# An eight-core encoder layer: the order of all five engines' lists, two more slots for the first split weights, and new buffer addresses

## What was changed

The lists of calls on SyncE, GpSimd, TensorE, ScalarE and VectorE and the order of `T_TABLE` are permuted; nearly every call is in both versions once. Blocks 2 and 3 of the split weights go to two new slots, `first_hi` and `first_lo`, and so the hi part of a block waits for the sum two blocks back only from the seventh on; the new slots share addresses with what segments 1 and 2 write, which therefore waits for the first four sums. All addresses in `AT` are new.

```diff
+        w_first = [sb(f"first_{part}", [P, WR, D], F32R) for part in ("hi", "lo")]
-        def slot(u_):
-            return SPLIT_AT[u_] % WR
+        def w_part(part, u_):
+            n = SPLIT_AT[u_]
+            return (w_first if WR <= n < 2 * WR else w)[part][:, n % WR]
...
# ScalarE, w_high
-                if n >= WR:
-                    act.wait_ge(summed, LAST_G[SPLIT[n - WR]] + 1)
-                act.activation(w[0][:, n % WR], wraw[:, u_ % RAW], ACT.Copy).then_inc(w_hi, 1)
+                if n >= 2 * WR:
+                    act.wait_ge(summed, LAST_G[SPLIT[n - (2 if n < 3 * WR else 1) * WR]] + 1)
+                act.activation(w_part(0, u_), wraw[:, u_ % RAW], ACT.Copy).then_inc(w_hi, 1)
# ScalarE, x_high, and VectorE, x_low
+                if s_:
+                    act.wait_ge(summed, 2 * WR)
...
# TensorE, around the prompt's output projection
+            project(28, 1)
...
+            project(29, 0)
             weigh(1)
-            project(26, 0)
-            project(27, 0)
-            project(26, 1)
-            project(27, 1)
+            weigh(0)
             dt_by_token(2)
-            project(28, 0)
-            project(29, 0)
-            project(28, 1)
+            project_out_prompt(1)
+            project_out_prompt(0)
+            project(29, 1)
+            add_partial(0)
+            add_partial(1)
             dt_sums_rest()
-            project(29, 1)
             project(30, 0)
-            project_out_prompt(0)
-            project_out_prompt(1)
-            add_partial(0)
-            turn_rest("B", 0, 0)
-            add_partial(1)
-            turn_rest("B", 0, 1)
+            project(30, 1)
+            turn_h_prompt()
...
# TensorE, the sample's attention and its output projection
+            project(46, 1)
+            score(5)
+            weigh(2)
+            weigh(3)
+            score(6)
...
+            score(9)
+            project_out(0)
+            turn(6)
...
+            spread_prompt(4)
+            project_out_early(1)
             weigh(9)
+            spread_prompt(5)
+            project_out_early(0)
             project_out(3)
+            spread_prompt(6)
             turn_h(0)
             turn_h(1)
             query(0)
-            spread_prompt(5)
             query(1)
             peer_score(NP)
-            spread_prompt(6)
             spread_prompt(7)
...
# VectorE, the sample's attention and state-space norm
-            invert(4)
-            y_norm("s")
...
+            take(5)
+            take(7)
+            take(6)
+            invert(9)
+            y_norm("s")
+            prompt_weights(1)
```

More of the change, by code:

```diff
@@ L211 @@
[L211 to L215, removed]
@@ new lines @@
+    "h1_lo": 143072, "h2_hi": 203936, "h2_lo": 125920, "rstd": 195744, "wraw": 158176, "w_hi": 98400, "w_lo": 109536,
[3 rows of a table added]
+    "adt": 176480, "dbias": 220992, "alog": 166368, "btw": 77056, "dt_raw": 223712, "dt_u": 224128, "dt_t": 220576,
+    "dt_t2": 224672, "dt_s": 76576, "dt_prod": 220480, "adt_btw": 76992, "far": 77792, "wst": 191712, "dirw": 77376,
+    "grow": 81792, "ms": 172896, "mp": 214368, "drow": 201184, "nrow": 140704, "btok1": 125920, "btok2": 34976,
+    "xw1": 172192, "xw2": 50816, "state1": 212320, "state2": 167680, "gate_s": 32928, "gate_p": 72128,
@@ L514, in _ @@
             w_use(0)
+            x_piece(0, 0)
+            load(stack[:], pick_of, stack_in)
             load(ncol[:], norm_col, norm_in)
-            x_piece(0, 0)
+            x_piece(0, 1)
             w_use(1)
-            x_piece(0, 1)
             x_piece(0, 2)
-            x_piece(0, 3)
-            x_piece(0, 4)
-            load(taps[:], conv_w, consts_in)
             load(drow[:], rows_bcast(d_row, SSD_W), drow_in)
             load(dbias[:], dt_bias, dt_in)
-            load(cm[:], consts, cm_in)
-            load(cbias[:], conv_b, consts_in)
[L527 to L538, removed]
+            x_piece(0, 3)
+            w_use(2)
+            w_use(3)
+            x_piece(0, 4)
+            load(alog[:], a_log, dt_in)
+            load(taps[:], conv_w, consts_in)
+            x_piece(1, 0)
+            load(cm[:], consts, cm_in)
+            load(btw[:], between, btw_in)
+            x_piece(1, 1)
+            load(dirw[:], direction, dt_in)
+            x_piece(1, 2)
+            bias_table(1)
+            bias_table(0)
+            load(cbias[:], conv_b, consts_in)
             w_use(4)
@@ L570, in _ @@
             w_use(27)
+            streamed(2)
+            prompt_out(4)
+            prompt_out(5)
+            prompt_out(6)
+            prompt_out(7)
+            prompt_out(0)
             streamed(1)
-            prompt_out(0)
-            prompt_out(4)
             prompt_load(xo["p"][:], x_own[:, 1], own_in["p"])
-            streamed(0)
-            streamed(2)
-            streamed(3)
+            prompt_out(1)
             w_use(28)
-            prompt_load(wrow_ffn["p"][:], rows_bcast(norm_ffn, D), ffn_in["p"])
-            prompt_out(1)
-            prompt_out(5)
             w_use(29)
             prompt_out(2)
-            prompt_out(6)
             prompt_out(3)
-            prompt_out(7)
-            w_use(30)
-            streamed(6)
-            load_keys()
-            streamed(7)
-            streamed(4)
-            streamed(5)
+            load(io[:], iota, tables_in)
+            prompt_load(wrow_ffn["p"][:], rows_bcast(norm_ffn, D), ffn_in["p"])
+            streamed(0)
+            streamed(3)
+            streamed(5)
+            load_keys()
+            streamed(6)
+            streamed(4)
+            streamed(7)
+            streamed(8)
+            w_use(30)
+            streamed(9)
+            streamed(15)
             streamed(11)
-            streamed(9)
-            streamed(8)
+            streamed(10)
             w_use(31)
-            streamed(10)
+            streamed(14)
             streamed(13)
             streamed(12)
-            streamed(14)
-            streamed(15)
             w_use(32)
+            bias_table(9)
             w_use(33)
+            bias_table(3)
             w_use(34)
-            bias_table(3)
+            bias_table(5)
+            bias_table(4)
+            w_use(35)
+            bias_table(7)
             bias_table(2)
+            bias_table(6)
             bias_table(8)
-            bias_table(9)
-            bias_table(4)
-            bias_table(5)
-            bias_table(7)
-            w_use(35)
-            bias_table(6)
             w_use(36)
@@ L782, in _ @@
             up_rows(22)
-            up_rows(23)
-            down_rows(0)
-            down_rows(1)
+            down_rows(5)
             down_rows(2)
             down_rows(3)
+            down_rows(1)
+            down_rows(0)
+            down_rows(7)
+            down_rows(6)
             down_rows(4)
-            down_rows(5)
-            down_rows(6)
-            down_rows(7)
-            down_rows(8)
-            down_rows(9)
-            down_rows(10)
-            down_rows(11)
-            up_rows(24)
-            up_rows(25)
-            up_rows(26)
-            up_rows(27)
+            up_rows(24)
+            up_rows(23)
+            down_rows(9)
+            up_rows(25)
+            down_rows(11)
+            up_rows(26)
+            down_rows(10)
+            up_rows(27)
+            down_rows(8)
+            up_rows(28)
+            down_rows(14)
+            down_rows(15)
+            up_rows(29)
+            up_rows(30)
             down_rows(12)
             down_rows(13)
-            down_rows(14)
-            down_rows(15)
-            up_rows(28)
-            up_rows(29)
-            up_rows(30)
             up_rows(31)
             down_rows(16)
+            down_rows(19)
+            down_rows(18)
             down_rows(17)
-            down_rows(18)
-            down_rows(19)
             down_rows(20)
+            down_rows(23)
+            down_rows(22)
             down_rows(21)
-            down_rows(22)
-            down_rows(23)
             down_rows(24)
+            down_rows(27)
             down_rows(25)
             down_rows(26)
-            down_rows(27)
             down_rows(28)
+            down_rows(31)
             down_rows(29)
             down_rows(30)
-            down_rows(31)
             for n in range(NP, NU):
@@ L1357, in _ @@
             turn_v_first(0)
             project_own(19)
-            y_diag("s")
             project_own(20)
+            y_diag("p")
             square_sums(2)
             turn_v_first(1)
-            turn(0)
-            turn_yn("p")
+            y_diag("s")
+            score(0)
             project(21, 0)
-            weigh(0)
             project(21, 1)
             project(22, 0)
-            spread_rstd(2)
             project(22, 1)
             project(23, 0)
-            score(1)
@@ L1373, in _ @@
             project(23, 1)
+            turn(0)
             project(24, 0)
-            turn_v_first(2)
-            turn(1)
```

(366 more changed lines are left out.)

462 lines of the change are left out of this document (199 added, 263 removed), and 49 rows, old and new, of tables (AT, T_TABLE).

## The computation

```python
hm = rms_norm(x, norm_mix_w)
q, k, v, z, xbc, dt_raw = split(hm @ w_in)              # w_in: 1024 x 3080
att = neighbourhood_attention(q, k, v, rpb)              # 8 heads, window 8 x 16 on a grid 64 wide
ssd = ssd_bidirectional(xbc, z, dt_raw, conv_w, ...)     # conv of 5 taps, scans forward and backward, gate, norm
x = x + concatenate([att, ssd]) @ w_out
hf = rms_norm(x, norm_ffn_w)
def retrieve(xb):                                        # PEER: 8 heads, 128 x 128 experts, 16 picks a head
    s = einsum('thzk,hznk->thzn', xb @ w_query, sub_keys)
    sv, si = top_k(s, 16)
    top_s, idx = top_k(sv[0] + sv[1], 16)
    act = gelu(einsum('td,thkd->thk', xb, expert_u[idx])) * softmax(top_s)
    return einsum('thk,thkd->td', act, expert_v[idx])
y = rms_norm(x + retrieve(hf), norm_final_w)
```

## Baseline

| what | value |
|---|---|
| time, median of 3 runs (lowest to highest) | 851.58 us (836.84 to 859.79) |
| the profiled execution: span of the slowest core, number 6 | 843.2 us |
| spans of the other cores in it | 827.8 to 839.6 us |
| TensorE busy (share of the span) | 671.2 us (80%) |
| VectorE busy | 501.3 us (59%) |
| ScalarE busy | 297.2 us (35%) |
| GpSimd busy | 275.0 us (33%) |
| moved by DMA, mean | 228.82 MB, 271 GB/s |
| of it by gathers (queue q0, software) | 167.78 MB, 60.0% of 16 engines' span |
| chain that ended last | TensorE 46%, DMA 29%, issue 7%, VectorE 6% |

### Profiler output for the unedited kernel

The page is one execution under the profiler, slowest core; times in us unless marked ns, Lnnn a source line. Parts: engine busy times, 40 slices in busy tenths (PEclk is TensorE's granted clock), DMA queues, the critical chain, the costliest instruction groups (busy, mean ns, idle before and its releaser), DMA issues.

```text
span 843.2 us, 9390 instructions; the slowest of 8 cores (827.8 to 843.2 us)
## 1 busy us (share of the span) xinstructions
PE 671.2 (80%) x2870; PEld 439.9 (52%) x2870; DVE 501.3 (59%) x1460; ACT 297.2 (35%) x696; POOL 275.0 (33%) x230
## 2 busy tenths in 40 slices
PE   5898999989989998987166749767687677777685
PEld 4897889856779986643033314333243333433232
DVE  4599773445898875905077355574745547465433
ACT  6576764136332433432032222323222321322223
POOL 3134230000334255313124333343443333442430
PEclk9999999978888889999579888989999988889889
DMA  8463723948747879899998999989999999999993
GB/s 222 142 158 125 216 79 122 279 166 279 275 144 226 292 216 316 255 329 329 329 313 287 314 309 325 337 313 334 331 337 337 326 338 334 327 330 334 333 339 158
DMA packets 48161, 228.82 MB, mean 271 GB/s; under 512 B 6352, under 2 KB 9680, under 8 KB 31600
## 3 DMA queue, kind: packets, MB, share of 16 engines
q0 software_dynamic: 27648, 167.78, 60.0%
q1 hardware_dynamic: 20464, 60.45, 23.3%
HBM read 227.56 MB, written 0.66 MB: 271 GB/s over the span
## 4 chain that ended last, share of the span: by engine, by line
PE 46%; DMA 29%; issue 7%; DVE 6%; ACT 5%; POOL 5%; SPq 1%; POOLq 0%; DVEq 0%; ACTq 0%
DMA rows<-in_experts,idx 17%; PE acc L843 15%; PE tr L1286 15%; POOL rows L712 3%; DMA vrows<-in_experts,idx_p 3%; DMA xo_s<-in_x_own 2%; DMA wo_p<-in_w_out 2%; DVE junk L2461 2%; DMA xraw<-in_xT 2%; PE tr L1012 2%; DMA urows<-in_experts,idx_p 2%; ACT a L1819 1%; PE acc L848 1%; PE acc L1265 1%; PE tr L1192 1%
## 5 line engine op out<-in xcount | busy, mean ns | idle before, releaser
L1286 PE MATMUL tr<-rows,diag 128*128 128x512 f32 x512 | 267.9, 684 | 109.1 <-ACT diag L1825 109.1
L2461 DVE SCALAR_TENSOR_TENSOR junk<-rows,hf_s 128x1024 f32<-128x1024 f32 x128 | 155.2, 1225 | 161.0 <-DMA rows<-in_experts,idx 160.5
L712 POOL DMA_INDIRECT rows<-in_experts,idx x128 | 160.0, 1250 | 262.6 <-PE tr L1286 178.7
L1286 PEld LDWEIGHTS tr<-rows,diag 128*128 128x128 f32 x512 | 109.4, 220 | 256.2 <-issue 131.4
L843 PE MATMUL acc<-h_hi,w_hi 128*128 128x462 f32 (+1 forms) x272 | 109.3, 402 | 13.6 <-DVE h_lo L2105 8.0
L843 PE MATMUL acc<-h_lo,w_hi 128*128 128x462 f32 (+1 forms) x272 | 105.1, 386 | 0.0
L843 PE MATMUL acc<-h_hi,w_lo 128*128 128x462 f32 (+1 forms) x256 | 99.0, 387 | 0.0
L690 POOL DMA_INDIRECT urows<-in_experts,idx_p x32 | 38.8, 1212 | 121.3 <-PE tr L1192 66.5
L843 PEld LDWEIGHTS acc<-h_hi,w_hi 128*128 128x128 f32 x272 | 55.8, 205 | 23.2 <-DVE h_lo L2105 8.0
L843 PEld LDWEIGHTS acc<-h_lo,w_hi 128*128 128x128 f32 x272 | 56.1, 206 | 3.2
L843 PEld LDWEIGHTS acc<-h_hi,w_lo 128*128 128x128 f32 x256 | 52.9, 207 | 3.4
(11 more groups left out here) (324 smaller groups left out, 890.6 us busy)
## 6 DMA issues: line engine op xcount, KB each, us to landing
wraw<-in_w_in SPq DMA_DIRECT2D x40, 512.0 KB, 4.5
stream<-in_w_query SPq DMA_DIRECT2D x16, 512.0 KB, 10.4
wq<-in_w_query SPq DMA_DIRECT2D x16, 512.0 KB, 28.8
wo_p<-in_w_out SPq DMA_DIRECT2D x8, 512.0 KB, 15.4
wo<-in_w_out SPq DMA_DIRECT2D x8, 512.0 KB, 9.3
xraw<-in_xT SPq DMA_DIRECT2D x8, 462.0 KB, 7.6
bias<-in_bias_s SPq DMA_DIRECT2D x8, 288.0 KB, 8.5
rows<-in_experts,idx POOLq DMA_INDIRECT x128, 10.5
```

The costliest lines, as they stand in the source:

```text
L712: pool.indirect_dma_start(out=rows[p % RING][:], out_offset=None, in_=experts, in_offset=bass.IndirectOffsetOnAxis(ap=idx[:, n, j:j + 1], ...
L1286: mm = pe.matmul(st_y[:, h * 512:(h + 1) * 512], diag[:, p % RING], rows[p % RING][:, D + h * 512:D + (h + 1) * 512], start=(p == 0), stop ...
L2461: own.add(dve.scalar_tensor_tensor(junk[:, p % 2], rows[p % RING][:, 0:D], 1.0, hf["s"][:], ALU.mult, ALU.mult, accum_out=dots[:, n, j:j + ...
```

## Expected

TensorE was taken to bound the kernel up to about 300 us, the DMA engines from 350 us; about 8 us earlier prompt gathers gave 843 - 8 = 835 us for the profiled execution, and 837 us was predicted, from 820 to 854.

## On the chip

Change in run time: +1.9%.

| | before | changed |
|---|---|---|
| median (lowest to highest), 4 executions each | 855.68 us (836.84 to 865.73) | 858.46 us (851.66 to 865.11) |
| ratio, with its 95% interval | | 1.0186 (1.0112 to 1.026) |
| profiled execution, span of the slowest core | 843.2 us | 858.7 us |

The changed kernel is slower by 1.9%, clear of noise; whether by more or less than 2% the interval leaves open. The ratio leaves out executions in which the cores of one half of the chip ran later and at a lower clock than those of the other half, so it need not be the ratio of the medians.

A forecast was written before the change was run, and what follows sets the result against it.

The forecast's parts named there:

- The clock as a term of the sum: Before 300 us, TensorE's clock was 0.81; denser work there may lose part of it; no size was given.
- The 8 us that the order was to bring: Up to 300 us: fewer TensorE waits bring the prompt's gathers, and so the end, about 8 us forward.
- 4 us from the start: First 50 us: of 4.8 us that TensorE idles after its first matmul, 4 are saved.
- 4 us from small waits: After the first 50 us, up to 300 us: TensorE's waits shrink by 4 us more.
- The 3.0 us wait on the convolution's input: Counted among TensorE's waits of the beginning; this 3.0 us was said to be able to go.
- DMA bound from 350 us on: From 350 us the DMA engines bound the kernel, shares 1.00 and 0.99 at 325 and 334 GB/s.
- The way to slower that was named: Sample's norm behind five heads' softmax: late picks, DMA dry around 400 us for some 20 us, 868 us; over 2% slower: 0.11.

## Review

### Why the prediction was wrong

- **The measured outcome and its main cause.** 837 us (820 to 854) were forecast, and 858.46 us were measured, a ratio of 1.0186. The main cause is TensorE's clock: from about 77 us on it was held at 0.81 of full speed on all eight cores of the profiled execution, where in the kernel before only cores 6 and 7 were held, from about 166 us on. With the changed kernel's stall at 61 us filled with idle matmuls and nothing else altered, the time was 1.0048 of that of the kernel before (840.66 us, where the kernel before took 841.36 in the same lot of executions) in place of 1.0186, and 4 of 52 pairs of neighbouring cores lost the clock (a mean under 0.89 over the span) in place of 24 of 36; the prompt's first gather went out at 205 to 217 us in place of 225 to 231. The kernel with the stall and the one with it filled ran in two lots, on two chips, each beside the kernel before. Over all executions, those of the kernel before with a lost clock taken in, the difference is smaller: medians of 858.57 us (9) and 848.2 us (36), 1.2%. With the clock kept, the new order is still about 4 us the slower one.
- **How the change brings it about.** In the new order TensorE comes to its wait for VectorE's weighted tokens at 60.9 us in place of 66.5 (one core of each kernel), because it starts better and sums that stood ahead of the wait are now behind it; VectorE, which has 8.7 us of other work ahead of these tokens in both lists, lets it go on at 64.9 in place of 69.3. So TensorE idles for 3.5 to 4.2 us in place of 1.8 to 2.8, its clock falls to 0.50, and dense work follows at once. From 64 to 80 us, which hold the time at 0.50 and the first at 0.81, the mean clock of a core is 0.67 to 0.86, against 0.89 or 1.00 before. A stall of the kernel before at the same place, lengthened to 4.7 to 7.8 us, gave 11 of 24 pairs under 0.89 (12 of 68 beside it) and a ratio of 1.0214, of which 6.6 us are the hold itself. What decides between a core pair that is held and one that is not after the same stall was not found, nor why the longer stall took fewer pairs than the changed kernel's, and a fall needs no stall just ahead: cores 6 and 7 of the kernel before fell at about 166 us after some 90 us at 1.00.
- **The page on it.** The Trainium skill, in "TensorE: Matmul & The Clock Gate", section "Seeing it yourself", tells of a peak-current limiter that takes a die to 13/16 of the full clock once three of its cores run dense matmuls, a third state beside the two levels of 1.2 and 2.4 GHz, and says that all-zero operands do not trip it. The level agrees: the records show 0.81 between 0.50 and 1.00. The zeros agree as far as they were tried: with the projections on zeros, and the queries and expert rows still on real values, the kernel before had no pair in 40 under 0.89 and the changed kernel 7. The extent does not: the clock was lost by pairs of cores, in one execution of the changed kernel cores 6 and 7 (0.877 and 0.869) and not cores 4 and 5 (0.902 and 0.903), and the measurement decides.
- **The clock as a term of the sum.** The prediction saw 0.81 in the stretch from 250 to 300 us of one core and said that denser work may lose part of it, but gave that no term, and looked for it before 300 us and not at 77. This is the step that failed: the clock was the largest term. A core of a pair that loses the clock takes 849.5 us, one that keeps it 830.5, and the slowest of eight sets the time. The share of pairs that lose it went from 32 of 144 to 24 of 36. Taken per core, the mean went from 0.22 x 851.7 + 0.78 x 825.5 = 831.3 us to 0.67 x 849.5 + 0.33 x 830.5 = 843.2 us, 12 us more. With the old share the changed kernel would be at 0.22 x 849.5 + 0.78 x 830.5 = 834.7 us: 3.4 us are the order's and 8.5 us the clock's. When the clock is lost matters too. In the profiled execution of the changed kernel cores 0, 1, 4 and 5 were held a second time, from about 270 to 425 us, and have the lowest mean clocks (0.840 to 0.855), but they are not the slowest: 845.2 to 853.0 us, where the cores held only once, until 240 us, took 850.1 to 858.7.
- **The 8 us that the order was to bring.** Forecast as 4 us from the start and 4 us from small waits, all reaching the prompt's first gather. This step failed as well. Of the start's 4 us less than half came: the products up to the last own block ahead of the stall at 61 us are done 1.8 us earlier, as a mean over the eight cores (from 3.1 us earlier to 0.9 later), and in the first 58 us TensorE idles 12.4 us in place of 13.2. The 3.0 us wait on the convolution's input, counted to the beginning, is at 236.54 us on the profiled core, behind the first gather at 214.73, so it could not bring that gather forward. With the projections on zeros, so that the clock stayed up at least until then, the new order was ahead by only 0.4 us at the first query product of the prompt on one core, and lost that too: between the first and the third query product stand one more half block, a wait of 2.55 us for the weights, and a restart of the clock, so the first gather went out at 214.11 us and not at 209.44. The medians of the two kernels on zeros were 842.57 and 837.68 us. TensorE's saved waits were taken to reach the gather; what stands ahead of it in the list was not counted.
- **DMA bound from 350 us on.** This held: 334 GB/s from 600 to 700 us in both, and the 15 us between the ends of the two profiled executions are close to the 13 us between their first gathers and to the 16 us that the 5.2 MB not moved by 430 us take at that rate.
- **The way to slower that was named.** The sample's first picks did come later, at 430.47 and not at 401.70 us on the slowest core of each, but the DMA engines did not run dry: their share was 0.97 from 400 to 450 us, and the fifth gather, for which the kernel before waits 20.66 us behind the first four, went from 427.28 to only 435.56 us. That was not the cause.

### What to carry to other kernels

When all eight cores run dense fp32 products in step, ask of each stall of TensorE not only how long it is but what comes after it: after one of 4 us most pairs of cores were held at 0.81 and took 19 us more than the others, and filling it with idle matmuls gave back 1.4% of the time, by the ratios to the kernel before. Follow the list of each engine backwards from what starts the stage that bounds the end (here the prompt's first gather), and count what stands ahead of it; time saved earlier is lost if one half block moves in front. Take the clock of every core in many executions before blaming the order: two executions of one kernel differed by 51 us (833.88 and 884.88 us for the kernel before).

### What the runs showed of the hardware

- The clock was at 0.81 in pairs of neighbouring cores, not in whole halves of the chip: in one execution of the kernel before cores 4 and 5 had 0.816 and 0.806, cores 6 and 7 0.878 and 0.873, cores 0 to 3 0.901 to 0.906, with spans of 883.1, 829.5 and 827.5 us for cores 4, 6 and 0.
- Once held, the clock stayed at 0.81 for long: on core 3 of the changed kernel it was 0.81 from about 79 to 240 us, but for the time at 0.50 after stalls, and 1.00 from 244 us on.
- A fall to 0.81 came 4 to 9 us after a return from 0.50 (at 75 to 79 us in the changed kernel, at 61 and 89 us with the split weights back in two slots, at 83 us with the longer stall), but also after some 90 us at 1.00 without a stall (cores 6 and 7 of the kernel before, at 166 us).
- Zeros as operands kept the clock of the kernel before up in 10 executions, and only lessened the loss in the changed one (7 of 40 pairs under 0.89 against 24 of 36; the prompt's and the sample's queries and the expert rows still had real values).
- More work can take less time: 8.14 us of idle matmuls, some 4 us more than the wait they filled, brought the ratio to the kernel before from 1.0186 to 1.0048.
